# Feed-forward products of two column chunks at a time as seven quarter products

**Profile.** How to read it: one execution, slowest core, us unless ns; L and a number is a source line. 1 busy time by engine, 2 the same in 40 slices (tenths; PEclk the granted TensorE clock), 3 DMA queues, 4 the chain that set the end, 5 groups by cost and what they waited for, 6 DMA issues and landing times.

```text
span 1032.6 us, 13504 instructions
## 1 busy us (share of the span) xinstructions
PE 1020.1 (99%) x5494; PEld 862.1 (83%) x5494; DVE 639.1 (62%) x810; ACT 519.0 (50%) x647; POOL 109.9 (11%) x90
## 2 busy tenths in 40 slices
PE   9999999999999999999999999999999999999997
PEld 8977888888888888888888888788888889999885
DVE  6986655454557667764545457676463657777564
ACT  6427534344377668653443446654544453444533
POOL 4992100000020320010000002100000000000000
PEclk9999999999999999999999999999999999999999
DMA  8866855455444532575555554655455345545521
GB/s 328 267 189 116 302 196 197 174 197 191 176 163 163 204 123 82 204 265 180 188 184 183 204 174 159 228 207 217 167 204 191 135 164 207 200 164 182 205 104 42
DMA packets 30814, 191.68 MB, mean 186 GB/s; under 512 B 3736, under 2 KB 6296, under 8 KB 8992
## 3 DMA queue, kind: packets, MB, share of 16 engines
q1 hardware_dynamic: 25632, 179.84, 48.5%
q0 software_dynamic: 2096, 7.79, 3.1%
q10 hardware_dynamic: 3024, 3.18, 1.2%
HBM read 187.58 MB, written 3.21 MB: 185 GB/s over the span
## 4 chain that ended last, share of the span: by engine, by line
PE 91%; DVE 5%; DMA 2%; issue 1%; ACT 1%; POOL 0%; SPq 0%; ACTq 0%; POOLq 0%; DVEq 0%
PE bank L303 74%; PE bank L289 4%; PE bank L291 4%; PE bank L290 4%; DVE bank L1684 4%; PE bank L339 2%; DMA raw<-in_ws 1%; PE bank L428 1%; PE bank L643 0%; DMA u_scr<-arena 0%; PE bank L740 0%; PE bank L777 0%; DVE arena L1664 0%; ACT arena L1284 0%; DVE bank L1679 0%
## 5 line engine op out<-in xcount | busy, mean ns | idle before, releaser
L1479 DVE TENSOR_TENSOR w_lo<-raw,w_hi 128x2048 fp32r<-128x2048 f32 x157 | 360.3, 2297 | 209.7 <-ACT w_hi L991 209.5
L991 ACT ACTIVATE w_hi<-raw 128x2048 fp32r<-128x2048 f32 x168 | 321.1, 1911 | 166.0 <-PE bank L303 146.7
L303 PE MATMUL bank<-w_hi,x_hi 128*128 128x512 f32 x800 | 220.6, 397 | 0.2
L303 PE MATMUL bank<-w_lo,x_hi 128*128 128x512 f32 x800 | 214.5, 390 | 0.0
L303 PE MATMUL bank<-w_hi,x_lo 128*128 128x512 f32 x800 | 214.4, 390 | 0.0
L303 PEld LDWEIGHTS bank<-w_hi,x_lo 128*128 128x128 f32 x800 | 150.2, 188 | 32.3
L303 PEld LDWEIGHTS bank<-w_lo,x_hi 128*128 128x128 f32 x800 | 150.2, 188 | 31.9
L303 PEld LDWEIGHTS bank<-w_hi,x_hi 128*128 128x128 f32 x800 | 144.9, 188 | 31.6 <-issue 3.9
L303 PE MATMUL bank<-w_hi,z_hi 128*128 128x512 f32 x320 | 94.0, 393 | 0.1
L303 PE MATMUL bank<-w_lo,z_hi 128*128 128x512 f32 x320 | 92.8, 389 | 0.0
L303 PE MATMUL bank<-w_hi,z_lo 128*128 128x512 f32 x320 | 92.8, 389 | 0.0
(11 more groups left out here) (246 smaller groups left out, 966.3 us busy)
## 6 DMA issues: line engine op xcount, KB each, us to landing
raw<-in_ws SPq DMA_DIRECT2D x168, 1024.0 KB, 4.8
arena<-u_scr ACTq DMA_DIRECT2D x16, 142.0 KB, 4.7
arena<-in_rows POOLq DMA_DIRECT2D x2, 1024.0 KB, 5.5
toep<-bias_row POOLq DMA_DIRECT2D x1, 1536.0 KB, 34.9
h<-in_x_tok SPq DMA_DIRECT2D x2, 512.0 KB, 4.0
raw<-in_ws SPq DMA_DIRECT2D x2, 512.0 KB, 8.0
arena<-in_rows POOLq DMA_DIRECT2D x2, 512.0 KB, 4.8
arena<-toep POOLq DMA_DIRECT2D x1, 1024.0 KB, 10.6
```

Source lines behind the costliest of these rows:

```text
L303: ins = pe.matmul(dst, tok(a_part, k, t), w_part[:, s, c], start=first and j == 0 and i == 0, stop=last and j == 2 and i == len(ks) - 1)
L991: act.activation(w_hi[:, g % SPLIT, :], raw[:, g % RAW, :], ACT.Copy).then_inc(hi_done, 1)
L1479: dve.tensor_tensor(w_lo[:, g % SPLIT, :], raw[:, g % RAW, :], w_hi[:, g % SPLIT, :].bitcast(F32), ALU.subtract).then_inc(lo_done, 1)
```

**Starting point.**

| | us |
|---|---|
| device time, median (range) | 1034.81 (1034.55 to 1035.42) |
| span of the profiled execution | 1032.6 |
| TensorE busy | 1020.1 (99%), 5494 matmuls |
| VectorE busy | 639.1 (62%) |
| ScalarE busy | 519.0 (50%) |
| GpSimd busy | 109.9 (11%) |
| TensorE's share of the chain that ended last | 91% |
| a 1 MB weight piece, issue to landing (168 loads) | 4.8 |

**Task.**

```python
D_MODEL, SEQ, D_FF = 1024, 256, 2816

def swiglu(x, w_gate, w_up, w_down):
    return (jax.nn.silu(x @ w_gate) * (x @ w_up)) @ w_down

# in first_block, for each of the two layers i
u = rms_norm(h, ffn_norm_g[i])
h = h + swiglu(u, ffn_w_gate[i], ffn_w_up[i], ffn_w_down[i])
```

**Modification.** Chunks 3 to 10 of each layer are taken in four pairs. With the two token tiles as rows and the two halves of the input features as the inner index, a pair is a 2 x 2 product of blocks, x (A11, A12; A21, A22) by weights (B11, B12; B21, B22). It is now made of seven products of one operand each (12 matmuls) instead of eight. The weight operands are B11, B22, B21 and the sums T1 = B11 + B12, T2 = T1 + B22, T3 = T2 + B21 and T4 = B12 + B22, which GpSimd writes as fp32 into three new buffers, and which are then split like pieces; B12 is loaded but isn't an operand itself. Four sums of x blocks are made once in a layer. Three results pass through SBUF (one copy by ScalarE and one subtraction or addition by VectorE each), while others are left in a bank to be added to. The two down pieces of a pair are used one pair later, one between B22 and B21 and the other ahead of T3. The first three chunks stay as they were. Transposes of the hidden values have one bank instead of two, and the scratch memory for DMAs that GpSimd issues is set to 8192.

```diff
+PAIR_OPS = ("B11", "T1", "T2", "B22", "even", "B21", "T4", "odd", "T3")
+PAIR_OPS_END = ("B11", "T1", "T2", "B22", "B21", "T4", "even", "T3", "odd")
...
+DOWN_AT = {0: 2 * PLAIN, GU - 1: FFN_OPS - 2, GU - 2: FFN_OPS - 1}
+for _q in range(PAIRS):
+    DOWN_AT[PLAIN + 2 * _q - 2] = pair_at(_q, "odd")
+    DOWN_AT[PLAIN + 2 * _q - 1] = pair_at(_q, "even")
+def ffn_pieces():
+    order = list(range(2 * PLAIN + 1))
+    for q in range(PAIRS):
+        if q:
+            order += [pair_at(q, "B11"), ("B12", q), pair_at(q - 1, "odd"), pair_at(q, "B22")]
+        else:
+            order += [pair_at(q, "B11"), ("B12", q), pair_at(q, "B22")]
+        if q == PAIRS - 1:
+            order += [pair_at(q, "B21"), pair_at(q, "even"), pair_at(q, "odd")]
+        else:
+            order += [pair_at(q, "even"), pair_at(q, "B21")]
+    return order + [FFN_OPS - 2, FFN_OPS - 1]
...
+SUMS = []
+for _layer in range(2):
+    SUMS += [(_layer, 0, "T1"), (_layer, 0, "T4"), (_layer, 0, "T2")]
+    for _q in range(PAIRS):
+        SUMS.append((_layer, _q, "T3"))
+        if _q < PAIRS - 1:
+            SUMS += [(_layer, _q + 1, "T1"), (_layer, _q + 1, "T4"), (_layer, _q + 1, "T2")]
+SUM_NO = {key: i + 1 for i, key in enumerate(SUMS)}
+SUM_SLOT = {"T1": 0, "T2": 1, "T3": 1, "T4": 2}
+SUM_OF_OP = {G[f"ffn{layer}"] + pair_at(q, name): (layer, q, name) for layer, q, name in SUMS}
+PARTS = {"T1": ("B11", "B12"), "T2": ("T1", "B22"), "T3": ("T2", "B21"), "T4": ("B12", "B22")}
...
+        q_hi = sb("q_hi", [P, 4, 4, P], F32R)
+        q_lo = sb("q_lo", [P, 4, 4, P], F32R)
...
+        sums = view(5120, 3, HALF)
+        q_f32 = view(5120, 4, 4, P)
+        x_f32 = view(9216, KB, SEQ)
...
+        def operand(o):
+            if o in SUM_OF_OP:
+                return sums[:, SUM_SLOT[SUM_OF_OP[o][2]], :]
+            return raw[:, PIECE_OF[o] % RAW, :]
...
+                    if not isinstance(PIECES[g - RAW], tuple):
+                        lo_ready(sp, PIECES[g - RAW])
+                    if g - RAW in LAST_SUM:
+                        sp.wait_ge(S("sums"), LAST_SUM[g - RAW])
...
+            def product(key, o, a_hi, a_lo, b, start, release):
+                pe.wait_ge(hi_done, o + 1)
+                begin(b)
+                for j, (a_part, w_part) in enumerate(((a_hi, w_hi), (a_lo, w_hi), (a_hi, w_lo))):
+                    if j == 2:
+                        lo_ready(pe, o)
+                    for k in range(4):
+                        ins = pe.matmul(banks[b][:, :], a_part[:, k, :], w_part[:, o % SPLIT, k * 512:(k + 1) * 512],
+                                        start=start and j == 0 and k == 0, stop=j == 2 and k == 3,
+                                        skip_group_check=not start)
+                end(key, b, ins, o, release)
...
-                def down(q):
-                    for a in range(2 if q < 5 else 1):
-                        i = 2 * q + a
-                        g = g0 + (down_at(q) + a if q < 5 else 32)
-                        wait_job(("hid", layer, i))
-                        pe.wait_ge(hi_done, g + 1)
-                        for n in range(2):
-                            for t in range(TT):
-                                b = 4 + 2 * n + t
-                                if i == 0:
-                                    begin(b)
-                                ins = passes(g, banks[b][:, :], z_hi, z_lo, t, [(2 * i + k) % KB for k in range(2)],
-                                             [slice(k * D + n * 512, k * D + (n + 1) * 512) for k in range(2)],
-                                             i == 0, i == GU - 1, n == 0 and t == 0)
-                                if i == GU - 1:
-                                    end(("ffn", layer, n, t), b, ins, g if n == 1 and t == 1 else None,
-                                        (S("h_done"), 4 * (m + 1) + 2 * n + t + 1))
-                                elif n == 1 and t == 1:
-                                    ins.then_inc(w_used, 1)
-                                if i == GU - 1 and (n, t) in ((0, 1), (1, 0)):
-                                    h_job(m + 1, 0, n)
-                        if q == 4 and a == 0:
-                            hidden_job(GU - 1)
-                for i in range(GU):
-                    token_chunk(("gu", layer, i), g0 + gu_at(i), x_hi, x_lo, ready=ready_from(m) if i == 0 else None,
-                                release=lambda t: (S("hidden"), 2 * (GU * layer + i) + t + 1),
-                                between=(lambda: hidden_job(i - 1)) if i else None,
-                                hooks=later(m, 1) if i == 0 else {})
-                    if i >= 2 and i % 2 == 0:
-                        down(i // 2 - 1)
-                down(5)
...
+                for i in range(PLAIN):
+                    token_chunk(("gu", layer, i), g0 + 2 * i, x_hi, x_lo, ready=ready_from(m) if i == 0 else None,
+                                release=lambda t: (S("hidden"), MADE_NO[layer, i, t]),
+                                between=(lambda: hidden_job(0)) if i == 1 else None, hooks=later(m, 1) if i == 0 else {})
+                down(0)
+                pe.wait_ge(S("q_lo"), layer + 1)
+                for q in range(PAIRS):
+                    odd, even = pair_chunks(q)
+                    n = PAIRS * layer + q + 1
+                    b1, b2, b4 = (0, 2, 1) if q % 2 == 0 else (2, 0, 1)
+                    t0, t1 = slice(0, P), slice(P, 2 * P)
+                    at = {name: g0 + pair_at(q, name) for name in PAIR_OPS}
+                    def of_x(k, t):
+                        return x_hi[:, 4 * k:4 * k + 4, t], x_lo[:, 4 * k:4 * k + 4, t]
+                    def of_q(j):
+                        return q_hi[:, j, :, :], q_lo[:, j, :, :]
+                    product(("p1", n), at["B11"], *of_x(0, t0), b1, True, (S("c_11"), 2 * n - 1))
+                    hidden_job(odd - 1)
+                    product(("p5", n), at["T1"], *of_q(0), b4, True, (S("c_22"), 2 * n - 1))
+                    product(("p6", n), at["T2"], *of_q(1), b1, False, (S("c_12"), 2 * n - 1))
+                    hidden_job(odd - 2)
+                    product(("p3", n), at["B22"], *of_q(2), b4, False, (S("c_12"), 2 * n))
+                    if q < PAIRS - 1:
+                        down(odd - 1)
+                    product(("p2", n), at["B21"], *of_x(1, t0), b2, True, (S("c_11"), 2 * n))
+                    product(("p7", n), at["T4"], *of_q(3), b1, False, (S("c_22"), 2 * n))
+                    down(odd - 2 if q < PAIRS - 1 else odd - 1)
+                    product(("p4", n), at["T3"], *of_x(1, t1), b1, False, (S("hidden"), MADE_NO[layer, odd, 1]))
+                hidden_job(GU - 1)
+                down(GU - 4)
+                hidden_job(GU - 2)
+                down(GU - 1)
+                down(GU - 2)
...
+            def input_sums(m):
+                layer = PAIRED.index(m)
+                for n_ in range(2):
+                    for t in range(TT):
+                        freed(pool, ("tr", m, n_, t))
+                a11, a12 = x_f32[:, 0:4, 0:P], x_f32[:, 4:8, 0:P]
+                a21, a22 = x_f32[:, 0:4, P:2 * P], x_f32[:, 4:8, P:2 * P]
+                link(pool.tensor_tensor(q_f32[:, 0, :, :], a21, a22, ALU.subtract))
+                link(pool.tensor_tensor(q_f32[:, 1, :, :], q_f32[:, 0, :, :], a11, ALU.subtract))
+                link(pool.tensor_tensor(q_f32[:, 2, :, :], q_f32[:, 1, :, :], a12, ALU.add))
+                pool.tensor_tensor(q_f32[:, 3, :, :], a11, a21, ALU.subtract).then_inc(S("q_sums"), 1)
+                pool.wait_ge(S("q_hi"), layer + 1)
+                pool.wait_ge(S("q_sums"), layer + 1)
+                pool.tensor_tensor(flat4(q_lo), flat4(q_f32), flat4(q_hi).bitcast(F32), ALU.subtract).then_inc(S("q_lo"), 1)
...
+            def weight_sum(layer, q, name):
+                g0 = G[f"ffn{layer}"]
+                one, two = PARTS[name]
+                if name == "T1":
+                    if q:
+                        lo_ready(pool, g0 + pair_at(q - 1, "T1"))
+                    else:
+                        pool.wait_ge(S("q_lo"), layer + 1)
+                elif name == "T4":
+                    if q:
+                        lo_ready(pool, g0 + pair_at(q - 1, "T4"))
+                    else:
+                        for n_ in range(2):
+                            for t in range(TT):
+                                pool.wait_ge(*jobs[(PAIRED[layer], n_, t)])
+                elif name == "T2":
+                    if q:
+                        lo_ready(pool, g0 + pair_at(q - 1, "T3"))
+                else:
+                    lo_ready(pool, g0 + pair_at(q, "T2"))
+                if one[0] == "B":
+                    loaded(pool, piece_of_part(layer, q, one))
+                    first = raw[:, piece_of_part(layer, q, one) % RAW, :]
+                else:
+                    pool.wait_ge(S("sums"), SUM_NO[layer, q, one])
+                    first = sums[:, SUM_SLOT[one], :]
```

(181 more changed lines are left out.)

116 lines of the change are left out of this document (70 added, 46 removed).

**Outcome.** Run time went up by 5.1%.

The kernel with the change takes 1087.15 us (median of 4 runs, 1086.25 to 1089.44), against 1034.93 us beside it: the ratio is 1.0507, with a 95% interval of 1.0492 to 1.0522. It is 5% slower, some 52 us, and lies far outside the forecast range of 1011 to 1028 us.

What follows compares the result with a forecast made beforehand. The prediction took TensorE to set the time where the change acts: 1034.8 us, less 21.8 us of its work, plus 2 us of waits, gives 1015 us, with a range of 1011 to 1028 us.

Steps and rivals of the forecast that it cites:

- TensorE sets the time; one of eight products goes: Feed-forward pairs: TensorE, busy 99% of the span, loses one of eight quarter products per pair, 21.8 us in all.
- VectorE needs 26 us of a pair's 30.6, ScalarE 22, with slack enough: Each pair: both engines' work fits within TensorE's 30.6 us; single-product operands have 3 us of slack, about 1 us used up.
- GpSimd's 18.5 us lie beside the rest: Each pair: GpSimd's four weight sums of about 4.6 us, 18.5 us together, lie beside TensorE's path if they keep up.
- Waits of 2 us in all: Allowance for added waits in the eight pairs: 0.2 to 0.3 us a pair, 2 us in all.
- The strongest way to the other side: Pairs: VectorE's splits stretch to 3.01 us whenever GpSimd sums, a pair takes about 35 us, total about 1048; slower: 0.07.

**Why the prediction was wrong.**

The main cause: VectorE's weight splits and GpSimd's weight sums, both with two inputs in SBUF, ran one after the other instead of side by side. A pair of chunks has 18.6 us of sums and 21.9 us of such VectorE work, 40.5 us in turn; the two middle pairs measured 40.1 and 41.4 us, where two chunks with their down pieces had taken 33.75. With the sums cut to 128 of 2048 columns (narrow sums) and nothing else changed, a pair took 30.9 us and the kernel 1023.2 us instead of 1087.2. With the low half of the x sums moved off GpSimd as well it took 1015.6 us, 71.5 us less. Of these at most 6.4 us come from operands that are late because a sum takes long, as fills in place of the sums showed. So this one contention cost some 65 us, and turned the gain of about 19 us that the same order gives with the sums cut short into a loss of 52.

Point by point:

- *TensorE sets the time; one of eight products goes, 12 matmuls in 2.72 us, eight times: 21.8 us.* Right as work, but in the kernel as it is VectorE and GpSimd set the time of a pair. A pair took 30.92 us with narrow sums (forecast 30.6), 2.8 us less than the 33.75 us of before. Without full sums and without the subtraction of the x sums on GpSimd TensorE was busy for 998.2 us, 21.9 less than the 1020.1 of before.
- *VectorE needs 26 us of a pair's 30.6, ScalarE 22, with slack enough.* Right as work: 25.2 and 21.3 us with narrow sums, and TensorE without a wait in that pair. The order of nine splits a pair, each with half the time from buffer to use, held.
- *GpSimd's 18.5 us lie beside the rest.* This step failed. The durations were right (4.64 us a sum alone), but the forecast added up each engine for itself, with 26 and 18.5 us both under 30.6. The two loads share one resource, and the sum that mattered was theirs together.
- *Waits of 2 us in all.* Far too small for the kernel as it is. TensorE waited 38.9 us for splits and 7.8 us in chunk 1 of the two layers. Most of the latter is the same contention: the subtraction that makes the low half of the x sums, 4.63 us on GpSimd, stretched one split to 5.03 us; made on VectorE instead, the wait fell from 3.88 to 1.15 us in each layer and the time by 7.6 us. Behind its waits TensorE was also slower: its 5398 matmuls were busy for 1025.6 us, against 998.2 for the same number without full sums and without that subtraction, and the mean granted clock was 0.978 against 0.998. The forecast had no term for that. Without full sums and without that subtraction on GpSimd, the kernel measured 1015.6 us; that this is the 1015 of the forecast says only that its other terms were about right, as this kernel doesn't compute the whole sums.
- *The strongest way to the other side: splits stretched from 2.29 to their longest of 3.01 us while GpSimd sums, 1048 us.* The right place, with the wrong mechanism and size, and given only 7%. A stretch by a third was taken from the longest split of the kernel before, in which splits and long GpSimd reads hardly ever met. Where they meet, a split has to wait for the rest of the sum, and once for the rest of one and the whole of the next: 8.08 us in all, ending 2.15 us behind the second.

The trace of before held the sign in the very 3.01 us that were taken for a third more. The longest split stood beside an addition of GpSimd that reads SBUF:

```profile
92.12 4.60 POOL L906 TENSOR_TENSOR h<-h,arena 128x512 f32<-128x512 f32 x2 [9.72 <-DVE z_lo L1726]
```

```profile
93.08 2.48 DVE L1479 TENSOR_TENSOR w_lo<-raw,w_hi 128x2048 fp32r<-128x2048 f32 x1 [1.04 <-ACT w_hi L991]
95.86 3.01 DVE L1479 TENSOR_TENSOR w_lo<-raw,w_hi 128x2048 fp32r<-128x2048 f32 x1 [0.29 <-ACT w_hi L991]
```

GpSimd's two additions end at 96.72, and the split ends 2.15 us later, just as in the kernel with the change. The second addition took 3.35 us, where the median of its line is 1.29, as it had to wait for the split ahead of it. So 3.01 us was no limit of a stretch, but the wait for what was left of an addition (0.86 us) and the split's own time.

Elsewhere the trace of before looks harmless, for a reason that it also shows. From 10 to 110 us GpSimd was busy for 62% of the time. But the VectorE operations beside its long splits in the convolution stage had a bank among their operands:

```profile
42.60 2.83 DVE L1684 SCALAR_TENSOR_TENSOR bank<-arena,prm,bank 128x256 f32<-128x256 f32 x7
42.63 4.64 POOL L870 TENSOR_TENSOR w_lo<-raw,w_hi 128x2048 fp32r<-128x2048 f32 x1
```

Seven operations in 2.83 us beside one of 4.64: neither is stretched, and all 112 of that line and form took 0.478 to 0.487 us. These VectorE operations take one input from PSUM. The Trainium skill (SBUF — State Buffer, Who interferes with whom) says that a VectorE operation with at most one SBUF input, outside its two-port modes, does not contend with GpSimd. The trace agrees, and so does that of the kernel with the change, with 0.68 us for a subtraction with a bank input beside a 5.75 us sum.

The other explanations are out as main causes. Cutting each sum into four instructions left the time at 1092 us: the wait moved from VectorE to GpSimd, and the total stayed. Moving the sums to VectorE, by far the busier engine, which then made every one of them in full, made the kernel 38 us faster than with GpSimd (1049.4 us). Sums of 128 columns that came as late as full ones, behind 4.6 us of fills that read nothing, gave 1029.7 us. A small part is left over: of the 71.5 us, some 62 lie in the pairs of both layers (from the start of the first product to that of the last, 146.9 us in the first layer and 146.0 in the second, against 115.5 in each with narrow sums) and 7.6 with the x sums. In the profiled execution the first feed-forward layer also began 3.1 us later than before (112.25 against 109.11). In the other kernels, which have the same code up to there, it began at 109.4 to 111.2, so this is not put down to the change.

**What to carry to other kernels.**

When work is moved to an idle engine, add up not only each engine but also what two engines share: for VectorE and GpSimd, all VectorE operations with two SBUF inputs plus all GpSimd operations that read SBUF must fit in the time of the stage together. Evidence that two engines run side by side counts only for the same kinds of operands; look where the inputs of both lie before you read the durations. Look also at what stands beside the longest instance of a group before you take its length as a bound. Here quarter products would pay if the sums could be had without GpSimd's reads. With the sums on VectorE they don't: the second pair took 33.98 us against 33.75, and the kernel 1049.4 us against 1034.8. Less the 7.6 us of the x sums it would still be 1041.8, an estimate.

**What the runs showed of the hardware.**

- A split on VectorE (two SBUF inputs) and an addition or subtraction on GpSimd that reads SBUF ran one after the other, at the grain of an instruction: a split of 2.28 us took 3.38 us behind a 512-column addition (1.25 us alone), the addition 3.33 us behind a split, in alternation.
- Not every GpSimd operation that reads SBUF shuts out a split for its whole length. In the kernel before, a power of 128x16 values began 0.25 us ahead of a split, and both kept their own length (2.89 and 2.29 us). A multiplication and addition of 128x16 values, in one instruction, begun behind a split took 2.21 us instead of 0.21:

```profile
336.41 2.29 DVE L1479 TENSOR_TENSOR w_lo<-raw,w_hi 128x2048 fp32r<-128x2048 f32 x1
...
347.10 2.29 DVE L1479 TENSOR_TENSOR w_lo<-raw,w_hi 128x2048 fp32r<-128x2048 f32 x1 [0.62 <-ACT w_hi L991]
```

```profile
336.56 2.21 POOL L943 TENSOR_SCALAR arena<-st 128x16 f32<-128x16 f32 x1 [9.45 <-DVE st L1771]
...
346.56 0.21 POOL L943 TENSOR_SCALAR arena<-st 128x16 f32<-128x16 f32 x1 [4.81 <-DVE st L1771]
346.85 2.89 POOL L944 TENSOR_TENSOR st<-arena,st 128x16 f32<-128x16 f32 x1
```

- GpSimd's fills, which only write, passed beside VectorE's splits: 4.62 us for eight, with splits at their 2.29 us.
- After waits of TensorE of about 4 us the granted clock fell. Behind a wait of 3.96 us in the kernel with the change it was 0.66 in the next 5 us. Behind the 3.88 us wait of the kernel with narrow sums the granted clock from 137 to 142 us was 0.68, and four matmuls that take 0.91 us from start to start of a group at 2.4 GHz took 1.74 us, about the pace of the lower level of 1.2 GHz. In the kernel with the change the mean granted clock was 0.978, from 0.999. TensorE's waits for splits and in chunk 1 came to 46.7 us, and its matmuls took 27.4 us more than in the kernel without full sums and without the x sums' subtraction on GpSimd, so such waits cost more than their own length.

```profile
136.71 1.95 PE L408 MATMUL bank<-w_hi,x_hi 128*128 128x512 f32 x4 [3.88 <-DVE arena L1827]
138.45 1.91 PE L408 MATMUL bank<-w_hi,x_lo 128*128 128x512 f32 x4
```

```profile
137.00:142.00 5.00, 5.00 (x16) 3.92 (x16) 2.15 (x1) 0.00 (x0) 1.16 (x1) 0.68 0.97 352
```
